# Giving each weight block the on-chip slot that has been free longest, in place of eight slots in fixed turns

### What is the reference?

```python
def trunk_layer(x, mod, lp, k_ctx=None, v_ctx=None):
    sh1, sc1, g1, sh2, sc2, g2, sh3, sc3, g3 = mod        # silu(cond) @ w_ada + b_ada
    h = modulate(rms_norm(x, lp['g_ff1']), sh1, sc1)
    x = x + 0.5 * g1 * swiglu(h, lp['w_ff1_in'], lp['w_ff1_out'])
    h = modulate(rms_norm(x, lp['g_mix']), sh2, sc2)
    proj = h @ lp['w_in']                                 # p | q | k | v | gates
...
    a = pool_mixer(p, lp['w_pool'], lp['pool_scale']) @ lp['w_br_pool']
    b = att @ lp['w_br_att']                              # att: context or latent attention
    merged = gates[:, :, 0] * a + gates[:, :, 1] * b
    x = x + g2 * (merged @ lp['w_out'])
    h = modulate(rms_norm(x, lp['g_ff2']), sh3, sc3)
    x = x + 0.5 * g3 * swiglu(h, lp['w_ff2_in'], lp['w_ff2_out'])
    return x, k, v
```

### What was edited?

Slots are kept in a list of free ones. A unit takes the slot at its head, and a slot joins the tail when its unit is given back, in the order of the list of steps. The load waits for the last unit that sat in that slot; the landing counts (`16 * n` on the slot's semaphore) follow the uses of each slot. The sequence of units, their number, the number of slots and all computing steps stay. For units 0 to 15 the slots are those of before; from position 16 on they differ.

```diff
-        self.given_back = set()
+        self.free = list(range(NSLOT))
         self.loaded = 0
+        self.slot = []
+        self.uses = [[] for _ in range(NSLOT)]
...
     def load(self):
-        while self.loaded < len(self.wseq) and (self.loaded < NSLOT or self.loaded - NSLOT in self.given_back):
+        while self.loaded < len(self.wseq) and self.free:
+            slot = self.free.pop(0)
+            self.slot.append(slot)
+            self.uses[slot].append(self.loaded)
             self.put("wload", self.loaded)
             self.loaded += 1
+    def landed(self, u):
+        return self.uses[self.slot[u]].index(u) + 1
+    def before(self, u):
+        k = self.landed(u) - 1
+        return self.uses[self.slot[u]][k - 1] if k else None
     def give_back(self, *tag):
-        self.given_back.add(self.wpos[tag])
+        self.free.append(self.slot[self.wpos[tag]])
         self.load()
...
         def unit_landed(q, tag):
             u = o.wpos[tag]
-            q.wait_ge(ld_w[u % NSLOT], 16 * (u // NSLOT + 1))
+            q.wait_ge(ld_w[o.slot[u]], 16 * o.landed(u))
...
             def wload(u):
-                if u >= NSLOT:
-                    q.wait_ge(*unit_done(o.wseq[u - NSLOT][0]))
-                e.dma_start(out=WR[:, u % NSLOT, :], in_=wts[o.wseq[u][1], :, :]).then_inc(ld_w[u % NSLOT], 16)
+                if o.before(u) is not None:
+                    q.wait_ge(*unit_done(o.wseq[o.before(u)][0]))
+                slot = o.slot[u]
+                e.dma_start(out=WR[:, slot, :], in_=wts[o.wseq[u][1], :, :]).then_inc(ld_w[slot], 16)
```

More of the change, by code:

```diff
@@ L746, in unit_view @@
             nkc = 2 if tag[0] == "ffd" else 4 if tag[0] == "win" and tag[2] == "v" else 8
-            return WR[:, o.wpos[tag] % NSLOT, :].rearrange("p (kc n) -> p kc n", kc=nkc)
+            return WR[:, o.slot[o.wpos[tag]], :].rearrange("p (kc n) -> p kc n", kc=nkc)
         def unit_landed(q, tag):
             u = o.wpos[tag]
-            q.wait_ge(ld_w[u % NSLOT], 16 * (u // NSLOT + 1))
+            q.wait_ge(ld_w[o.slot[u]], 16 * o.landed(u))
         def unit_done(tag):
```

### What did one profiled run look like?

The page is one execution under the profiler, slowest core; times in us unless marked ns, Lnnn a source line. Parts: engine busy times, 40 slices in busy tenths (PEclk is TensorE's granted clock), DMA queues, the critical chain, the costliest instruction groups (busy, mean ns, idle before and its releaser), DMA issues.

```text
span 1634.6 us, 25410 instructions; the slowest of 8 cores (1628.0 to 1634.6 us)
## 1 busy us (share of the span) xinstructions
PE 1486.7 (91%) x8548; PEld 698.3 (43%) x8548; DVE 952.2 (58%) x1678; ACT 493.1 (30%) x739; POOL 158.3 (10%) x235
## 2 busy tenths in 40 slices
PE   1679999999999995698888998999999999999998
PEld 1224555455554442243444444444344444444443
DVE  2256666566666664464556564455376666666666
ACT  1552111111111126755646566144421111111110
POOL 2141000000000012300000000021210000000000
PEclk9889999999999997799999899999999999999999
DMA  9916233444223332357125265474222222222105
GB/s 172 241 31 95 38 67 54 76 78 78 50 55 65 66 91 103 93 126 160 32 59 140 88 152 128 112 181 78 52 40 37 36 37 37 38 38 39 27 1 206
DMA packets 35787, 134.69 MB, mean 82 GB/s; under 512 B 5072, under 2 KB 5200, under 8 KB 33616
## 3 DMA queue, kind: packets, MB, share of 16 engines
q0 software_dynamic: 22560, 79.88, 28.1%
q1 hardware_dynamic: 13104, 53.18, 9.4%
HBM read 191.95 MB, written 20.97 MB: 130 GB/s over the span
## 4 chain that ended last, share of the span: by engine, by line
PE 81%; DMA 5%; ACT 5%; DVE 4%; issue 4%; POOL 1%; DVEq 0%; ACTq 0%; POOLq 0%; SPq 0%
PE ps L838 48%; PE ps L898 18%; DMA arena<-wts 4%; PE ps L1087 3%; PE ps L1076 3%; PE ps L930 2%; PE ps L875 2%; ACT arena L1131 1%; PE ps L1022 1%; PE ps L1045 1%; DMA arena<-xin 1%; DVE arena L1312 1%; DVE arena L1249 1%; POOL arena L1544 1%; DMA arena<-ebias 1%
## 5 line engine op out<-in xcount | busy, mean ns | idle before, releaser
L838 PE MATMUL ps<-arena 128*128 128x512 bf16 (+1 forms) x4096 | 928.2, 375 | 27.7 <-DMA arena<-wts 9.8
L838 PEld LDWEIGHTS ps<-arena 128*128 128x128 bf16 x4096 | 397.3, 99 | 470.5 <-issue 63.6
L1312 DVE SCALAR_TENSOR_TENSOR arena<-ps,arena 128x512 f32<-128x512 f32 (+1 forms) x792 | 515.7, 712 | 7.6 <-PE ps L898 7.1
L898 PE MATMUL ps<-arena 128*128 128x512 bf16 (+1 forms) x1584 | 364.4, 371 | 30.3 <-DVE arena L1312 17.6
L1142 ACT ACTIVATE arena<-ps 128x512 f32<-128x512 f32 (+1 forms) x198 | 113.5, 574 | 814.0 <-PE ps L838 813.9
L1304 DVE TENSOR_TENSOR arena<-arena,ps 128x512 bf16<-128x512 f32 (+1 forms) x198 | 130.1, 657 | 376.8 <-PE ps L838 353.6
L898 PEld LDWEIGHTS ps<-arena 128*128 128x128 bf16 x1584 | 153.6, 98 | 208.1 <-issue 60.0
L1529 POOL DMA_DIRECT2D arena<-wts x150 | 80.1, 540 | 1200.4 <-PE ps L838 880.0
L1131 ACT ACTIVATE arena<-arena 128x512 bf16<-128x512 f32 (+1 forms) x108 | 80.4, 777 | 43.4 <-DVE arena L1249 23.0
L1249 DVE TENSOR_TENSOR arena<-arena 128x512 f32<-128x512 f32 (+1 forms) x92 | 60.8, 682 | 50.6 <-ACT arena L1122 34.8
L1207 ACT ACTIVATE arena<-ps 128x1024 bf16<-128x1024 f32 (+2 forms) x96 | 76.6, 830 | 20.6 <-PE ps L1022 20.5
(11 more groups left out here) (88 smaller groups left out, 685.3 us busy)
## 6 DMA issues: line engine op xcount, KB each, us to landing
arena<-wts POOLq DMA_DIRECT2D x150, 512.0 KB, 7.5
arena<-xin SPq DMA_DIRECT2D x8, 1024.0 KB, 13.7
xspill<-arena SPq DMA_DIRECT2D x4, 2048.0 KB, 6.3
arena<-xspill SPq DMA_DIRECT2D x4, 2048.0 KB, 14.0
yoT<-arena SPq DMA_DIRECT2D x32, 256.0 KB, 2.2
arena<-ebias SPq DMA_DIRECT2D x12, 640.0 KB, 5.6
arena<-ebias SPq DMA_DIRECT2D x8, 768.0 KB, 4.9
nkT<-arena SPq DMA_DIRECT2D x8, 256.0 KB, 3.6
```

The source lines that it names most:

```text
L838: mm = e.matmul(bank_ap(b)[:, 0:n], lhsT=w[:, kc, cs], rhs=xnview(kc, t), start=kc == 0, stop=kc == 7)
L898: mm = e.matmul(bank_ap(bk)[:, 0:n], lhsT=w[:, jj, m * 128:(m + 1) * 128], rhs=HB[:, HB_TURN[which, b, t] % 2, jj, 0:n], start=jj == 0, st ...
L1312: e.scalar_tensor_tensor(out=xview(m, t), in0=bank_ap(BANK["dn", which, b, t, m])[:, 0:n], scalar=DER[:, 6 * which + 2, m, cond:cond + 1], ...
```

### How fast was the old version?

| | |
|---|---|
| time, median of 3 runs | 1636.43 us (1636.18 to 1733.01) |
| the profiled execution's own time; its span on the slowest core | 1636.12 us; 1634.6 us |
| spans of the 8 cores | 1628.0 to 1634.6 us |
| TensorE (PE) busy | 1486.7 us, 91% of the span |
| VectorE (DVE) busy | 952.2 us, 58% |
| ScalarE (ACT) busy | 493.1 us, 30% |
| GpSimd (POOL) busy | 158.3 us, 10% |
| weight loads | 150, median 7.5 us from issue to landing |

### What was predicted before the run?

TensorE, busy 91% of the span, was taken to set the end; 3.1 us of wait and some of 1.7 us of clock off 1636.4 gave about 1632.5 us, range 1629 to 1637 us.

### What happened to the run time?

Change in run time: -0.38%.

The kernel with the new slot rule takes 1630.31 us (median of 7 runs), the kernel before 1636.58 us (median of 7 runs): ratio 0.9962, 95% interval 0.9951 to 0.9974, that is 4.3 to 8.0 us less. Three runs far above the others (1733.01 and 1854.57 us before, 1783.85 us after, this last one with one die at a lower granted clock) are left out of the ratio. The profiled execution took 1632.06 us; its spans by core are 1625.2 to 1630.5 us, with a mean of 1627.5 us against 1630.9 us before. (Lines moved: L852 is the old L838, L877 the old L863, L889 the old L875, L1326 the old L1312, L1544 the weight issue, once L1529, and L1551 POOL's squares, once L1536.)

A forecast was written before the change was run, and what follows sets the result against it.

The forecast's parts named there:

- the one after block 0: TensorE's wait for the up weights of block 1, from 134 to 141 us: 3.1 us lost, forecast to be won.
- the 32 us of waits in the preamble: TensorE's 32.4 us of weight waits at the preamble's matmuls, forecast to stay because those units keep their slots.
- the two waits of the gate and up matmuls before 88 us: Block 0's part of the 9.8 us of dense weight waits, forecast to stay because its units keep their slots.
- 3.1 us of idle time: From 134 to 141 us TensorE is busy 3.89 of 7.00 us; earlier loads were to win back the rest.
- up to 1.7 us of clock: In the 9 us after 141 us the granted clock is 0.81, worth up to 1.7 us; some was counted.
- POOL's four issues: The price: four weight issues of 0.59 us, 2.4 us, ahead of POOL's squares of the next tile.
- a slack of 3.7 us: Between the end of POOL's squares (95.56 us) and the matmuls reading them (99.24 us), said to cover the issues.
- The slower case: POOL's squares and scales late in tiles 3 and 4 of block 0; about 3 us net loss, about 1639 us.
- loads which come earlier after block 1 bring nothing: After block 1 no wait for weights is left, so earlier loads there were to gain nothing.

### Why was the prediction right?

The main cause: in the kernel before, the load of the up weights of block 1 could only be issued when block 0 had ended, because slots were handed out in turns and its turn fell on a slot still in use, while four other slots stood empty. TensorE then waited 1.5 to 3.5 us for it, and on the cores that waited longer the granted clock fell as well: on the slowest core the stretch that holds this wait (from the evictions of tile 3 of block 0 to those of its last tile) took 17.42 us, and after the change 12.46 us. With that single load moved to where a slot first comes free, and all later ones left at their places, the kernel took 1630.24 us against 1634.71 us on the same chip (ratio 0.9975, 0.9964 to 0.9986); with the other 44 loads early and this one and its three neighbours late, it took 1634.13 us (ratio 0.9999).

- **Where the time lies.** The forecast said that only waits of TensorE for weights can be won, and of these only the one after block 0. So it was: the 32 us of waits in the preamble stayed (32.4 us before, 32.8 us after), the two waits of the gate and up matmuls before 88 us stayed (6.7 us before, 6.4 us after), and the one at the step to block 1 went, on all 8 cores.
- **The size.** The forecast took 3.1 us of idle time and some part of up to 1.7 us of clock, about 3.9 us in all, from the slowest core. The term that it set too small is the clock: it is won in full. On that core (core 5) the step from block 0 to block 1 shrank from 17.42 to 12.46 us, by 5.0 us, which is 3.1 us of idle time, the 1.7 us that the lower clock cost (9.0 us at a mean of 0.81), and 0.2 us not traced. The clock's part is also seen directly: before, the eight up matmuls behind the wait took 3.47 us on core 5, and the same eight took 1.89 us on core 4. Core 4 and the three others with a wait of 1.5 to 1.8 us kept a granted clock of 1.00 behind it and lost only 1.7 to 1.9 us in this step.
- **The whole time.** The kernel went from 1636.58 to 1630.31 us, 6.3 us with an interval of 4.3 to 8.0. The mean span over the cores fell by 3.4 us. The metric is the slowest core, and that was one of those with the long wait, which gained 5.0 to 5.4 us in the step: in the profiled execution before, the four cores with the long wait had spans of 1632.2 to 1634.6 us, the other four 1628.0 to 1629.4 us. The remainder of about 1 us is not assigned to anything; it lies within the interval. That the forecast still held is owed to its range, which reached down to 1629 us.
- **The price.** The forecast gave POOL's four issues 2.4 us and a slack of 3.7 us before the matmuls that sum its squares. The issues took 2.19 us; after them, on core 0, the squares ended at 99.17 us and the matmuls started at 99.28 us, and in no core does TensorE wait for them between 90 and 126 us. The slower case, in which POOL's work comes too late, did not arise. But the slack was not 3.7 us everywhere: on core 0 it was 2.1 us before the change already, and after it the last square ended, by core, from 1.5 us ahead of the first of these matmuls to 0.1 us behind it, so little of the margin is left.
- **The other earlier loads.** The forecast said that loads which come earlier after block 1 bring nothing. With the 44 other loads early and these four late, the kernel took 1634.13 us against 1634.71 us, which bears it out to 0.1%.

The clock's part fits what the Trainium skill states: its page "TensorE: Matmul & The Clock Gate" (section "Terms") puts the penalty of throttling at about the time spent throttled, times the share of the clock that is missing. The 9.0 us x 0.19 here is the same product, taken over a window with its mean granted clock, and the 1.7 us that it gives leaves 0.2 us of the 5.0 us above open.

### What carries over to other kernels?

With a ring of slots and units of unequal lifetime, compare for each load the place where it is issued with the first place where any slot is free; a strict turn lets one long-lived unit hold up loads that have room. What this is worth is read from the waits of the bottleneck engine for those loads, not from how many loads move: here 48 moved and one counted. A wait can also cost what the clock loses behind it (1.7 us behind the 3.1 us here, none seen behind 1.5 to 1.8 us), so price a wait of TensorE with the granted clock of the stretch after it.

### What was not expected of the hardware?

Of every pair of cores (0 and 1, 2 and 3, 4 and 5, 6 and 7) one had the short wait and one the long one, both in the kernel before (1.5 to 1.8 and 3.1 to 3.5 us) and in the run with the four loads held back (1.6 to 1.7 and 3.4 to 3.9 us). Counted from each core's own first instruction, it is each time the core of the pair that issued its load later whose load took longer. In the chain of waits before (start, duration), core 4 and core 5:

```profile
131.46 5.14 DMA arena<-wts
```
```profile
133.95 6.75 DMA arena<-wts
```

Over the cores of the kernel before, the first load behind block 0 took 5.1 to 5.4 us on the earlier core of each pair and 6.8 to 7.2 us on the later one. Every core issues six loads within 4 us there, so the later one's would run beside its partner's if the two cores started together, which no trace here shows. On core 4 DMA moved 202 GB/s from 134 to 141 us and 150 GB/s from 141 to 150 us, at nearly the same busy share (1.07 and 1.03). The Trainium skill, "HBM Reference" (Specifications), states that the two cores of a pair share the bandwidth of one HBM domain. These figures agree with that, but no run here silenced one core of a pair, so the cause stays open.

In the profiles of these two kernels, behind a wait of 1.5 to 1.8 us the granted clock stayed at 1.00 (2.4 GHz) on all eight such cores. Behind a wait of 3.1 to 3.9 us it was at the lower level (1.2 GHz) for a part of the following stretch on all eight others.
